# A weight load moved ahead in its queue, and filler products on TensorE at the start of a recurrence

### What is the reference?

```python
h = rmsnorm(x, g_mix_pre)
q, k, v, pr = split(h @ w_in)                       # 1024 x 3328
o_att  = diff_attention(q, k, v)                    # 4 heads
o_rwkv = rwkv7(pr, shift_state, wkv_state)          # 8 heads of 64, a recurrence over tokens
x = x + rmsnorm(concat(o_att, o_rwkv) @ w_o, g_mix_post)
x = x + rmsnorm(conv_ffn(rmsnorm(x, g_ffn_pre)), g_ffn_post)
x = x + rmsnorm((p @ w_ple) * sigmoid(x @ w_ple_gate), g_ple)

# the recurrence of one head
s = s * w_t + (s @ -kk_t) (kk_t * a_t)^T + v_t k_t^T
y_t = s @ r_t
```

### What does the change do?

In `front` SyncE issues the loads of the first chunk pair (`pair0`) and of the sample's other half (`sample_kv`) after the last weight tile, no longer ahead of it. In `recurrence` TensorE issues 8 filler products at the opening, and 4 ahead of each of the 8 steps of turn 0. They are 128x128 by 128x128, of the constant `big`, and write to the bank `rc_sy`, which the first chain writes later.

```diff
                     sp.dma_start(sample[:, 0:2], o["rw"][:, 0:2, :, SAMPLE:SAMPLE + C]).then_inc(arrived["sample"], 16)
                     sp.dma_start(masks, a["masks"]).then_inc(arrived["masks"], 16)
-                    sp.dma_start(homes[0][:, 0:2], o["rw"][:, 0:2, :, 0:2 * C]).then_inc(arrived["pair0"], 16)
-                    sp.dma_start(sample[:, 2:4], o["rw"][:, 2:4, :, SAMPLE:SAMPLE + C]).then_inc(arrived["sample_kv"], 16)
                 fetch(t + RAW)
+            sp.dma_start(homes[0][:, 0:2], o["rw"][:, 0:2, :, 0:2 * C]).then_inc(arrived["pair0"], 16)
+            sp.dma_start(sample[:, 2:4], o["rw"][:, 2:4, :, SAMPLE:SAMPLE + C]).then_inc(arrived["sample_kv"], 16)
             sp.dma_start(homes[0][:, 2:4], o["rw"][:, 2:4, :, 0:2 * C]).then_inc(arrived["pair0_kv"], 16)
...
             turned = local = 0
+            spare = sy[:, 0:2].rearrange("p n t -> p (n t)")
+            keep_warm(nc, spare, big, 8)
             for i in range(TURNS + 1):
                 for step, c, n in steps(i):
                     b = c % 2
+                    if i == 0:
+
+                        keep_warm(nc, spare, big, 4)
                     if step == "first":
                         pe.wait_ge(loaded[of(c)], 16)
```

### What did one profiled run look like?

How to read it: one execution, slowest core, us unless ns; L and a number is a source line. 1 busy time by engine, 2 the same in 40 slices (tenths; PEclk the granted TensorE clock), 3 DMA queues, 4 the chain that set the end, 5 groups by cost and what they waited for, 6 DMA issues and landing times. The chain is left out here.

```text
span 700.3 us, 18736 instructions; the slowest of 8 cores (682.7 to 700.3 us)
## 1 busy us (share of the span) xinstructions
PE 616.6 (88%) x8079; PEld 587.8 (84%) x8079; DVE 387.5 (55%) x795; ACT 253.2 (36%) x520; POOL 96.4 (14%) x176
## 2 busy tenths in 40 slices
PE   3997999999899976698778899787789999999994
PEld 2997999999799976688778898665479999999994
DVE  4776588886977613476666686274311355550033
ACT  6733352452454200343333343155413532231132
POOL 0000035134343500001221100110000011010000
PEclk9999999999999995999999999999989999999997
DMA  6722032245223376903443100030013999888941
GB/s 201 219 61 90 31 111 71 105 111 146 81 76 129 128 177 170 276 34 93 124 123 104 61 4 4 13 70 0 1 49 90 310 344 287 289 269 272 280 148 32
DMA packets 49410, 90.76 MB, mean 130 GB/s; under 512 B 8496, under 2 KB 30256, under 8 KB 49328
## 3 DMA queue, kind: packets, MB, share of 16 engines
q1 hardware_dynamic: 45360, 75.91, 36.9%
q0 software_dynamic: 3968, 13.66, 5.6%
HBM read 78.63 MB, written 10.92 MB: 128 GB/s over the span
## 5 line engine op out<-in xcount | busy, mean ns | idle before, releaser
L289 PE MATMUL fr_proj<-fr_Hh,fr_wh 128*128 128x344 f32 (+2 forms) x392 | 126.9, 324 | 4.3 <-DVE fr_wl L479 4.3
L289 PE MATMUL fr_proj<-fr_Hl,fr_wh 128*128 128x344 f32 (+2 forms) x392 | 124.5, 317 | 0.0
L289 PE MATMUL fr_proj<-fr_Hh,fr_wl 128*128 128x344 f32 (+2 forms) x392 | 124.4, 317 | 0.0
L1612 PE MATMUL tl_acc<-tl_xg,weights 128*128 128x136 f32 x704 | 81.9, 279 | 1.4 <-DMA weights<-dram_w_up 1.4
L1612 PEld LDWEIGHTS tl_acc<-tl_xg,weights 128*128 128x128 f32 x704 | 81.7, 190 | 1.6 <-issue 1.6
L289 PEld LDWEIGHTS fr_proj<-fr_Hh,fr_wh 128*128 128x128 f32 x392 | 74.5, 190 | 7.8 <-DVE fr_wl L479 5.0
L289 PEld LDWEIGHTS fr_proj<-fr_Hl,fr_wh 128*128 128x128 f32 x392 | 74.5, 190 | 0.2
L289 PEld LDWEIGHTS fr_proj<-fr_Hh,fr_wl 128*128 128x128 f32 x392 | 74.4, 190 | 0.0
L1059 ACT ACTIVATE rc_z<-rc_lz 128x256 f32<-128x256 f32 x64 | 24.6, 384 | 66.7 <-DVE rc_um L998 51.0
L998 DVE TENSOR_TENSOR rc_um<-rc_lz,shared 128x256 f32<-128x256 f32 x64 | 26.7, 417 | 29.1 <-PE rc_lz L877 28.4
L381 ACT ACTIVATE fr_wh<-fr_raw 128x1024 fp32r<-128x1024 f32 x21 | 22.2, 1055 | 55.7 <-PE fr_proj L289 48.3
(11 more groups left out here) (325 smaller groups left out, 1264.4 us busy)
## 6 DMA issues: line engine op xcount, KB each, us to landing
weights<-dram_w_up SPq DMA_DIRECT2D x44, 512.0 KB, 6.1
fr_raw<-dram_w_in SPq DMA_DIRECT2D x26, 512.0 KB, 5.0
weights<-dram_w_down SPq DMA_DIRECT2D x16, 448.0 KB, 5.0
fr_X<-dram_xT SPq DMA_DIRECT2D x8, 515.0 KB, 5.5
rc_chunk<-dram_rw SPq DMA_DIRECT2D x4, 1024.0 KB, 10.8
weights<-dram_w_o SPq DMA_DIRECT2D x8, 512.0 KB, 10.5
weights<-dram_w_down SPq DMA_DIRECT2D x8, 512.0 KB, 5.1
weights<-dram_w_gate SPq DMA_DIRECT2D x8, 512.0 KB, 5.2
```

Source lines behind the costliest of these rows:

```text
L289: last = nc.tensor.matmul(home(n)[:, 0:size], w[:, b, k], x[:, k, at:at + size], start=(k == 0 and q == 0), stop=(k == KD - 1 and q == 2))
L1612: last = nc.tensor.matmul(out, ring[:, n % W_RING, k], x, start=(k0 + k == 0), stop=(k0 + k == KTOTAL[kind] - 1))
```

### How long did it take before?

| what | before |
| --- | --- |
| median of 3 runs (lowest, highest) | 699.52 us (696.21, 704.46) |
| the profiled execution: time, span of its slowest core (5) | 702.25 us, 700.3 us |
| spans of the 8 cores | 682.7 to 700.3 us |
| TensorE products / weight loads busy | 616.6 us (88%) / 587.8 us (84%) |
| VectorE / ScalarE / GpSimd busy | 387.5 / 253.2 / 96.4 us |
| granted TensorE clock of core 5, mean | 0.963 |

### Faster or slower?

The edit cost 0.68% of the run time.

The changed kernel took 702.91 us in the median of 20 runs, the kernel before 699.51 us in as many. In some executions the cores of one die run at a lower granted clock and take some per cent longer, whatever the kernel, so ratios are taken over the other executions, and they differ a little from the ratio of the medians: here the ratio is 1.0068 (95% interval 1.0043 to 1.0093), some 4.8 us slower, 3.0 to 6.5.

What follows compares the result with a forecast made beforehand. The prediction took SyncE's shift store to end the projections and TensorE's path to carry the added products. Load order 0 us plus fillers +1 us gave 700.5 us, range 695 to 706.

Steps and rivals of the forecast that it cites:

- The load order: Where the projections end: weights moved ahead of two loads, worth 0 us because the shift store ends the phase.
- the earlier weights would let TensorE finish some 5.8 us sooner: Last projection products: the 3.85 us of waiting and half of the 4.00 us go, an estimated 5.8 us.
- the phase's end would not move: Recurrence start at 269.54: SyncE issues the shift store until 264.4 and waits 3.8 us more, whatever the load order.
- the weights would land before TensorE is ready: Last projection weights, issued at 252.07 before: moved ahead of two loads, they should end TensorE's 3.85 us idle.
- the opening would stay at half clock: Recurrence opening: TensorE would idle longer ahead of it, so the earlier weights leave it at half clock.
- the upper level would come after about 5 us: Recurrence opening with fillers: half clock was assumed to hold for 5 us, the rest taking 6.6 us.
- The price of a filler: Turn 0 on TensorE: 40 products of 128 columns cost 9.4 us at half clock, 4.7 us at full clock.
- a loss of 1 us: Opening to 280: 8.7 us of half-clock work becomes 18.1 with the fillers, ending at 281.1 instead of 280.

### Why was the prediction right on the loads and off on the fillers?

The change makes the kernel 0.68% slower, 4.8 us. The main cause is the run time of the 40 filler products on TensorE, which lies on the path of the recurrence's first turn (turn 0, eight steps): with the fillers alone, in the load order of before, the ratio to the kernel before was 1.0053 (1.0023 to 1.0083) and the stretch from the recurrence's opening to the sample's final state, which is written in the second turn, took 35.4 us; with the new load order alone it was 1.0004 (0.9975 to 1.0034) and 30.1 us, as in the kernel before (29.8).

- **The load order is worth nothing.** The prediction said that the earlier weights would let TensorE finish some 5.8 us sooner, but that the phase's end would not move, because SyncE's wait for the store of the token-shift state ends it. Both steps held. Counted from the load of the sample's chunk, TensorE ended its last product after 11.5 us instead of 16.5 in the mean of eight cores (9.8 instead of 16.9 on core 5); yet it is 20.0 us from that load to the recurrence's opening, 20.1 before. On core 5 SyncE waited 4.0 us for the store, 3.8 before, and on every core of both traces the opening came 5.0 to 5.9 us behind the end of the store's issue. The time gained on TensorE turned into a longer idle at the barrier (8.10 us against 4.13 on core 5). That the weights would land before TensorE is ready held on five of the eight cores; on the other three it still waited 0.9 to 2.0 us.

- **The clock.** The prediction said that the opening would stay at half clock, and that with the fillers the upper level would come after about 5 us. That held too: on the eight cores the granted clock rose to its upper level 4.4 to 6.0 us after the opening, where the kernel before needed 7.5 to 10.6 us. On core 5 the first step, 5.4 us after the opening, already took 0.69 us, where it took 1.12 at half clock before.

- **The price of a filler is the step that failed.** The prediction read 16 records of 128x136 in 4.00 us at half clock as sixteen products, priced 40 fillers at 9.4 us at half clock and 4.7 at the full one, and came to a loss of 1 us. But the line that issues those products loops over eight tiles of the contraction: these are eight fp32 products, with two records each. (A step of the recurrence, too, is eight products in 16 records, and not the 16 products that the text ahead of the prediction calls it.) In the changed kernel four fillers are eight records and take 1.09 us at the full clock, 0.27 us each, so all 40 would take 10.9 us there, more than double the 4.7. The same sum with the right price (from the same row 0.47 us at half clock, 18.8 us for 40): 8.7 + 18.8 = 27.5 us of half-clock work, 5 us of it at half clock, the remaining 22.5 in 11.3 us, which makes 16.3 us instead of 10.5, or +5.8 us. That is still short of what it stands for, as turn 0 became 8.7 us longer: at the full clock a filler took 0.27 us, more than half of 0.47, and a step between fillers 0.61 us (1.70 less 1.09), more than half of the 0.85 us by which steps followed each other at half clock. So it is partly luck that +5.8 lies near the measured +4.8. The forecast of 700.5 us, 695 to 706, held the median of 702.91 us, but as a forecast of the loss its +1 us was too small, and a second miss, the time that comes back behind turn 0, worked the other way.

- **What came back.** Turn 0 grew by 8.7 us (9.2 to 17.9 us), the stretch to the sample's final state by only 5.1. Of the 3.6 us that came back, 2.6 are waits of TensorE whose releaser the profile does not show (5.5 to 2.9 us). Most of them belong to the loads under way at that time: with the tail's first weights loaded 45 us after the opening instead, these waits were 1.6 us in the kernel before, and none were left with the fillers. The prediction did not have this term. The last 1.0 us is not shown by a run; from the end of turn 0 to the final state the granted clock stood at half for 5.2 us in the kernel before and for 1.7 us in the changed one, in the mean of eight cores. On core 5 the first two steps of turn 1, which ran at half clock before and were followed by the next after 0.85 and 0.75 us, are now followed after 0.47 us.

- **Why warming did not pay.** By the length of a step at either clock (1.12 and 0.68 us) the higher clock can save an estimated 0.44 us for each of eight steps in turn 0, 3.5 us. With 12 fillers at the opening and none between the steps, the fillers took 4.75 us of TensorE ahead of the first step, turn 0 ended 2.1 us later than before, and the time was 1.0039 of before (1.0009 to 1.0070). Some 2.7 us thus came back, and not 3.5: two steps wait for VectorE in both kernels, 1.7 us before and 2.1 us then. The 28 fillers between the steps lengthened turn 0 by another 6.6 us.

### What carries over to other kernels?

Before pricing an inserted product, count how many records of the trace one product of the program makes, by the loop of the line that issues it: here an fp32 product is two records. At the opening of a phase that is bound by TensorE's own work, fillers were work like any other: 12 of them took 4.75 us and gave back 2.7. TensorE idled 8.10 us ahead of the opening in the changed kernel; whether fillers would pay there was not run. And before an earlier transfer is counted as a gain, look at what the phase's barrier waits for: here it was a small store at the end of the same queue.

### What was not expected of the hardware?

With the 40 fillers cut from 128 to 16 columns TensorE was busy for 5.00 of 5.00 us in one window after the other, and still the granted clock stayed at 0.50 until 28.0 to 30.7 us after the opening, on all eight cores; with fillers of 128 columns it was at its upper level after 4.4 to 6.0 us. So "busy" in the profile and a full clock are different things.

A filler of 16 columns cost 0.45 us at half clock. One of 128 columns cost hardly more there: on another core of the changed kernel 11 records took 2.68 us, or 0.49 us for two. The Trainium skill, "TensorE: Matmul & The Clock Gate", section "Back-to-back issue gap", says that in a stream of weight loads and products the spacing is set by both together; the trace agrees, in that an eighth of the columns with the same weight load saved next to nothing.

TensorE's waits without a shown releaser depended on other traffic: 5.5 us of them between the opening and the sample's final state in the kernel before, with 4 MB of weight loads under way, 1.6 us with these loads issued some 45 us after the opening. In the trace of the kernel before all 14 of them above 0.4 us, on eight cores, ended 1.3 to 1.5 us behind the landing of a 16 KB packet of the DMA queue that the page lists as "instruction" (q8). So a late fetch of TensorE's own instructions is the likely cause, though no run changed that fetch alone. The Trainium skill, "Runtime: NRT & Kernel Launch", section "Instruction fetch mechanics", describes engines that stream their instructions through a DMA queue of their own, at a cost that is mostly hidden; if these waits are such fetches, it was not hidden here.
